# A token-wise transformer tail pipelined over pairs of 128-token blocks

**Trace summary.** How to read it: one execution, slowest core, us unless ns; L and a number is a source line. 1 busy time by engine, 2 the same in 40 slices (tenths; PEclk the granted TensorE clock), 3 DMA queues, 4 the chain that set the end, 5 groups by cost and what they waited for, 6 DMA issues and landing times.

```text
span 3223.2 us, 54186 instructions; the slowest of 8 cores (3196.6 to 3223.2 us)
## 1 busy us (share of the span) xinstructions
PE 2170.7 (67%) x16751; PEld 1208.6 (37%) x16751; DVE 1850.5 (57%) x2388; ACT 1667.8 (52%) x2747; POOL 226.1 (7%) x205
## 2 busy tenths in 40 slices
PE   1566666556778788787878786737567475674855
PEld 0222333233444444444444443415234253341533
DVE  1234455557888988999999998942222222222222
ACT  2234445446677878777888887842222222223222
POOL 0000000000000000000000000000100101101011
PEclk9766767677888778787979785778788787887878
DMA  4000000693000000000000004150101201012011
GB/s 134 28 29 30 24 24 16 89 118 64 31 16 16 31 16 16 24 8 31 2 31 2 31 2 109 54 174 20 61 30 46 75 16 61 30 46 75 16 61 36
DMA packets 41825, 138.56 MB, mean 43 GB/s; under 512 B 4688, under 2 KB 11088, under 8 KB 40016
## 3 DMA queue, kind: packets, MB, share of 16 engines
q1 hardware_dynamic: 39008, 115.40, 10.5%
q0 software_dynamic: 2544, 19.70, 5.2%
HBM read 142.19 MB, written 29.36 MB: 53 GB/s over the span
## 4 chain that ended last, share of the span: by engine, by line
PE 43%; DVE 19%; ACT 14%; issue 13%; DMA 8%; POOL 1%; DVEq 1%; SPq 1%; ACTq 0%; POOLq 0%
DVE ABF L735 10%; PE B L436 8%; PE B L446 7%; PE B L356 5%; PE B L267 4%; PE B L283 4%; PE B L336 3%; ACT GB L556 3%; ACT ATS L563 3%; DMA F4a<-xk 3%; PE B L375 3%; DMA SBF<-g_post 2%; DVE GB L771 1%; PE B L417 1%; ACT YH L491 1%
## 5 line engine op out<-in xcount | busy, mean ns | idle before, releaser
L735 DVE TENSOR_TENSOR_SCAN ABF<-GB,ABF,ONE 128x512 f16<-128x512 f32 x960 | 1153.1, 1265 | 109.4 <-ACT GB L556 88.7
L556 ACT ACTIVATE GB<-B 128x512 f32<-128x512 f32 x1088 | 626.6, 612 | 422.7 <-DVE ABF L735 196.4
L563 ACT ACTIVATE ATS<-B 128x1024 f16<-128x1024 f16 x544 | 565.1, 1039 | 4.7 <-PE B L356 4.5
L356 PE MATMUL B<-I,ABF 128*128 128x128 f16 x4224 | 442.7, 252 | 101.1 <-DVE ABF L735 97.5
L356 PEld LDWEIGHTS B<-I,ABF 128*128 128x128 f16 x4224 | 303.9, 112 | 261.2 <-issue 260.1
L336 PE MATMUL B<-BIG,QTB 64*128 64x512 bf16 x1088 | 314.2, 462 | 102.6 <-ACT GB L556 102.2
L801 DVE TENSOR_TENSOR ATS<-GB 128x256 bf16<-128x256 f32 x256 | 108.9, 426 | 347.9 <-ACT GB L609 334.9
L609 ACT ACTIVATE GB<-B 128x256 f32<-128x256 f32 x256 | 98.1, 383 | 374.4 <-PE B L436 373.8
L375 PE MATMUL B<-ATS,BIG 128*64 128x128 f16 x4224 | 269.1, 255 | 33.2 <-ACT ATS L563 27.7
L436 PE MATMUL B<-HNT,BIG 128*128 128x256 bf16 x2048 | 281.3, 285 | 14.1 <-DVE HNT L783 14.1
L446 PE MATMUL B<-BIG,ATS 128*128 128x512 bf16 x1024 | 260.9, 380 | 0.0
(11 more groups left out here) (112 smaller groups left out, 2019.1 us busy)
## 6 DMA issues: line engine op xcount, KB each, us to landing
SBF<-g_post SPq DMA_DIRECT2D x48, 512.0 KB, 3.7
F4a<-xk SPq DMA_DIRECT2D x40, 512.0 KB, 4.0
F4b<-xk SPq DMA_DIRECT2D x40, 512.0 KB, 4.3
wus<-w_up POOLq DMA_DIRECT2D x8, 1024.0 KB, 33.2
wds<-w_down POOLq DMA_DIRECT2D x8, 1024.0 KB, 44.1
BIG<-wus SPq DMA_DIRECT2D x4, 2048.0 KB, 7.4
BIG<-wds SPq DMA_DIRECT2D x8, 1024.0 KB, 15.6
F4a<-w_in SPq DMA_DIRECT2D x8, 512.0 KB, 3.9
```

Of the source, the lines that this page charges most:

```text
L356: i_ = e.transpose(atp[q % 2][:, hh * 512 + j * 128:hh * 512 + (j + 1) * 128], src, I16[:, :])
L556: e.activation(out=gb[g % 3], in_=banks[2 + g % 3][:, :], func=AF.Sigmoid, scale=-0.125).then_inc(g_done, 1)
L563: e.activation(out=ats[q % 2], in_=atp[q % 2], func=AF.Copy).then_inc(ats_done, 1)
L735: e.tensor_tensor_scan(out=sh[g % 4], data0=gb[g % 3], data1=ONE[:, 0:1].to_broadcast([128, 512]), initial=1.0 if PAIRS[n][2] == 0 else sh ...
```

**Timings so far.**

| what | value |
|---|---|
| time, median of 3 runs | 3228.86 us (3228.11 to 3235.48) |
| the profiled execution, its own time | 3224.7 us |
| its span on the slowest core (core 6), first to last instruction | 3223.2 us |
| spans of the 8 cores | 3196.6 to 3223.2 us |
| mean granted TensorE clock of the cores | 0.779 to 0.791 |
| PE busy, share of the span | 2170.7 us, 67% |
| DVE, ACT, POOL busy | 1850.5, 1667.8, 226.1 us |

**Task.**

```python
mix = jnp.concatenate([y_pool, y_sb], axis=-1) @ w_out[i]
h = h + rms_norm(mix, g_mix_post[i])

m = rms_norm(h, g_mlp_pre[i]) @ w_up[i]
m = jnp.square(jax.nn.relu(m)) @ w_down[i]
h = h + rms_norm(m, g_mlp_post[i])

gate = jax.nn.sigmoid(h @ w_ple_gate[i])
e = rms_norm(p[i] @ w_ple_proj[i], g_ple[i])
h = h + gate * e
```

**Patch.** The token-wise part of each block is cut into small slots. A block's front (F: out projection to transposed MLP input) and its back (B: norm behind the MLP to the store) are lists of slots, each with a planned time in half rounds. Stage t runs the 34 MLP rounds of pair t; in the slots behind the rounds it runs the back of pair t-1 and the front of pair t+1, first block from time 0, second from time 33. Stages go from -1 (front of pair 0 alone) to 8 (back of pair 7 alone). All engines walk the same table; behind round i's own instructions each does its slots of round i. The slots are:

- F: Fl load of yscr and x (SP); Fm0, Fm1 out projection halves (PE, PSUM bank 1, 8 matmuls of 512 columns each); Fe0, Fe1 copies to FB (ACT); Fq sum of squares (ACT); Fr root (POOL: two 128x1 instructions, a power instead of Sqrt); Fx scale by root and gain (DVE); Fa add (POOL); Fs, Fw, Fn sum of squares, root, normalised copy (ACT, POOL, ACT); Fo store of h to the DRAM scratch `hscr` (SP); Ft 8 transposes (PE); Fu copy with gain (DVE); G0 gain row (SP).
- B: Bq, Br, Bx, Ba the same four steps on the MLP output; Bl load of h from `hscr` (SP); Bc cast (ACT); Bt, Bu transposes and copy; Bd load of p, transposed on the host (POOL's DMA queue, with a cast); Bp0, Bp1 projection of p (PE, bank 1, 2 matmuls each); Be0, Be1 copies (ACT); Bs, Bv, By norm of it (ACT, POOL, DVE); Bg0, Bg1 gate halves (PE, bank 1, 8 matmuls each); Bh0, Bh1 sigmoid (ACT); Bm product, Bf last add (POOL); Bo store (SP); G1, G2 gain rows (SP).

At a stage's start ACT and DVE copy the MLP output out of banks 4 to 7 (2 copies of 128x512 each) into the buffers MO. The one ReLU buffer `rC` now takes turns: ReLU of round i waits for the square of round i-1. The norm buffer `hn`, PSUM bank 1, `hB` (back) and `hF` (front) and the gain buffer exist once. Blocks go in reverse order. The Sqrt on ACT and the two transposes of p on PE are gone.

```diff
+B_TIME = {"Bq": 2, "Br": 3, "Bx": 5, "Ba": 6, "Bl": 5.5, "Bc": 9, "Bt": 10, "Bu": 11, "Bp0": 12, "Be0": 13, "Bp1": 14,
+          "Be1": 15, "Bs": 16, "Bv": 17, "Bg0": 20.5, "Bh0": 22, "Bg1": 23, "Bh1": 24, "By": 25, "Bm": 27, "Bf": 30,
+          "Bo": 32, "G1": 0, "G2": 12.5, "Bd": 1}
+F_TIME = {"Fl": 0.5, "Fm0": 3.5, "Fe0": 5, "Fm1": 6.5, "Fe1": 8, "Fq": 8.5, "Fr": 10, "Fx": 12, "Fa": 13, "Fs": 16.2,
+          "Fw": 17, "Fn": 19, "Fo": 16.1, "Ft": 20, "Fu": 21, "G0": 5.2}
+STAGES = range(-1, 9)
+
+
+def stage_side(t):
+
+    out = []
+    for j in range(2):
+        b, f = 2 * (t - 1) + j, 2 * (t + 1) + j
+        if 0 <= b < 16:
+            out += [(v + 33 * j, (k, b)) for k, v in B_TIME.items()]
+        if 0 <= f < 16:
+            out += [(v + 33 * j, (k, f)) for k, v in F_TIME.items()]
+    out.sort(key=lambda x: x[0])
+    rounds = [[] for _ in range(34)]
+    for v, s in out:
+        rounds[int(v / 2)].append(s)
+    return rounds
+
+
+STAGE_SIDE = {t: stage_side(t) for t in STAGES}
+C_ORDER = [s for t in STAGES for part in STAGE_SIDE[t] for s in part]
...
+        FB = GB[:, 0:1024]
+        yhC = GB[:, 1024:1536].bitcast(BF16).rearrange("p (c t) -> p c t", c=8)
+        gainC = SBF[:, :]
+        MO = [ABF[:, :].bitcast(F32), ATS[:, :].bitcast(F32)]
+        upT = [HNT[:, k * 2048:(k + 1) * 2048].rearrange("p (a t) -> p a t", a=8) for k in range(2)]
+        hT = QTB[:, :].rearrange("p (a t) -> p a t", a=8)
+        actT = [DT[:, 0:256], DT[:, 256:512], WPL[:, 0:256], WPL[:, 256:512]]
+        rC = YH[:, 0:512].bitcast(F32)
+        pT = DG[:, :].bitcast(BF16).rearrange("p (a t) -> p a t", a=2)
+        hF, hB = F4
...
+            def into_b1(slot, lhs, rhs, nk):
+                e.wait_ge(b1_free, B1[slot])
...
+                if k in ("Fm0", "Fm1"):
+                    hf = int(k[2])
+                    if b == 0:
+                        e.wait_ge(win_act, 12)
+                        e.wait_ge(win_dve, 12)
+                    e.wait_ge(d_yh, 16 * (b + 1))
+                    into_b1(s, lambda kc: yhC[:, kc, :], lambda kc: WOUT[:, kc, hf * 512:(hf + 1) * 512], 8)
...
+                elif k in ("Ft", "Bt"):
+                    e.wait_ge(c_hn, HN["Fn" if k == "Ft" else "Bc", b] + 1)
...
+                if n >= 2:
+                    e.wait_ge(c_relu, n - 1)
+                for kc in range(8):
+                    i_ = e.matmul(banks[2 + n % 2][:, 0:256], lhsT=WUP[:, kc, fc * 128:(fc + 1) * 128],
...
+                if fc == 0 and t > 0:
+                    e.wait_ge(mo_act, 2 * t)
+                    e.wait_ge(mo_dve, 2 * t)
+                e.wait_ge(c_act, n + 1)
...
+            for t in STAGES:
                 for i in range(34):
...
+                    if 0 <= t < 8:
+                        if i < 32:
+                            up(t, i)
+                        if i >= 2:
+                            down(t, i - 2)
+                    for s in STAGE_SIDE[t][i]:
+                        side(s)
...
+                elif k == "Bc":
+                    to_hn(s)
+                    e.wait_ge(b_sum, b + 1)
+                    e.activation(out=hn, in_=hB[:, :], func=AF.Copy).then_inc(c_hn, 1)
...
+            for t in STAGES:
+                if t >= 1:
+                    e.wait_ge(c_down, 32 * t)
+                    if t == 1:
+                        e.wait_ge(at_done, 2 * NPAIR)
+                    else:
+                        e.wait_ge(b_fin, 2 * t - 2)
                     for hf in range(2):
...
+                        e.activation(out=MO[0][:, hf * 512:(hf + 1) * 512], in_=banks[4 + hf][:, :],
+                                     func=AF.Copy).then_inc(mo_act, 1)
+                for i in range(34):
+                    if 0 <= t < 8 and i < 32:
+                        n = 32 * t + i
+                        e.wait_ge(c_up, n + 1)
+                        if n == 0:
+                            e.wait_ge(d_ys, 16 * 16)
+                            e.wait_ge(d_yp, 16 * 16)
+                        else:
+                            e.wait_ge(c_act, n)
+                        e.activation(out=rC, in_=banks[2 + n % 2][:, 0:256], func=AF.Relu).then_inc(c_relu, 1)
+                    for s in STAGE_SIDE[t][i]:
+                        side(s)
...
+                elif k == "Bx":
+                    e.wait_ge(b_root, b + 1)
+                    e.wait_ge(d_gain, 16 * (GN["G1", b] + 1))
+                    e.scalar_tensor_tensor(out=MO[b % 2], in0=MO[b % 2], scalar=col(8), in1=gainC,
+                                           op0=ALU.mult, op1=ALU.mult).then_inc(b_scaled, 1)
...
+            def root(slot, c, done):
+
+                e.wait_ge(c_hn, HN[slot] + 1)
+                e.tensor_scalar(out=col(c + 1), in0=col(c), scalar1=1.0 / D, scalar2=EPS,
+                                op0=ALU.mult, op1=ALU.add).then_inc(c_ms, 1)
+                n_ms[0] += 1
+                e.wait_ge(c_ms, n_ms[0])
+                e.tensor_tensor(out=col(c + 2), in0=col(c + 1), in1=MH[:, :], op=ALU.pow).then_inc(done, 1)
...
+                elif k == "Ba":
+                    e.wait_ge(b_scaled, b + 1)
+                    e.wait_ge(d_hb, 16 * (b + 1))
+                    e.tensor_tensor(out=hB[:, :], in0=hB[:, :], in1=MO[b % 2], op=ALU.add).then_inc(b_sum, 1)
...
+                if k == "Fl":
+                    if b == 0:
+                        e.wait_ge(d_yp, 16 * 16)
+                        e.wait_ge(d_ys, 16 * 16)
+                        e.wait_ge(s_done, 2 * NPAIR)
+                        e.wait_ge(win_act, 12)
                     else:
...
+                        e.wait_ge(b1_full, B1["Fm1", b - 1] + 1)
+                        e.wait_ge(c_hn, HN["Fn", b - 1] + 1)
+                        e.wait_ge(d_hs, 16 * b)
+                    e.dma_start(out=GB[:, 1024:1536].bitcast(BF16), in_=yscr[mb]).then_inc(d_yh, 16)
+                    e.dma_start(out=hF[:, :], in_=xk[4 * mb * 128:(4 * mb + 1) * 128, :]).then_inc(d_hf, 16)
+                elif k == "Fo":
+                    e.wait_ge(f_sum, b + 1)
+                    e.dma_start(out=hscr[b], in_=hF[:, :]).then_inc(d_hs, 16)
+                elif k == "Bl":
+                    if b == 0:
+                        e.wait_ge(win_dve, 12)
+                    else:
+                        e.wait_ge(d_out, 16 * b)
+                    e.wait_ge(d_hs, 16 * (b + 1))
+                    e.dma_start(out=hB[:, :], in_=hscr[b]).then_inc(d_hb, 16)
+                elif k == "Bo":
+                    e.wait_ge(b_fin, b + 1)
+                    e.dma_start(out=y_out[mb * 128:(mb + 1) * 128, :], in_=hB[:, :]).then_inc(d_out, 16)
+                elif k in ("G0", "G1", "G2"):
+                    row = int(k[1])
+                    n = GN[s]
+                    if n == 0:
+                        e.wait_ge(ysb_done, 16)
+                    else:
+                        last = GAINS[n - 1]
+                        e.wait_ge((f_scaled, b_scaled, b_pscaled)[int(last[0][1])], last[1] + 1)
+                    e.dma_start(out=gainC, in_=g_post[row:row + 1, :].partition_broadcast(128)).then_inc(d_gain, 16)
...
+        d["p_own"] = np.ascontiguousarray(p[0, b][toks].reshape(16, 128, 2, 128).transpose(0, 3, 2, 1).reshape(16, 128, 256))
```

More of the change, by code:

```diff
@@ L81, with places, turns_before @@
 LAST = slots_tail(0)
+B_TIME = {"Bq": 2, "Br": 3, "Bx": 5, "Ba": 6, "Bl": 5.5, "Bc": 9, "Bt": 10, "Bu": 11, "Bp0": 12, "Be0": 13, "Bp1": 14,
[19 more added lines that the diff above has]
+C_ORDER = [s for t in STAGES for part in STAGE_SIDE[t] for s in part]
+def places(kinds):
+    return {s: n for n, s in enumerate([s for s in C_ORDER if s[0] in kinds])}
+HN = places(("Fq", "Fs", "Fn", "Bq", "Bc", "Bs"))
+TP = places(("Ft", "Bt"))
+GN = places(("G0", "G1", "G2"))
+GAINS = [s for s in C_ORDER if s[0] in ("G0", "G1", "G2")]
+def turns_before(slot):
+    return sum(1 for s in C_ORDER[:C_ORDER.index(slot)] if s[0] in ("Ft", "Bt"))
 def bank1_uses():
     out, n = {}, 0
-    for s in FIRST + [s for part in SIDE for s in part] + LAST:
+    for s in FIRST + [s for part in SIDE for s in part] + LAST + C_ORDER:
+        if s[0] in ("Fm0", "Fm1", "Bp0", "Bp1", "Bg0", "Bg1"):
+            out[s] = n
+            n += 1
         if s[0] in ("vm", "wm", "km", "om", "qm", "um", "pm") or (s[0] == "t" and s[2] == 1):
@@ L91, in bank1_uses @@
     return out, n
-B1, NB1 = bank1_uses()
+B1, _ = bank1_uses()
+NB1 = B1["Fm0", 0]
 def build_program():
@@ L415, in pe @@
                     for hf in range(2):
[L416 to L423, removed]
@@ new lines, in dve @@
+            for t in STAGES:
+                if t >= 1:
+                    e.wait_ge(c_down, 32 * t)
+                    if t == 1:
+                        e.wait_ge(av_done, NPAIR)
+                    else:
+                        e.wait_ge(b_fin, 2 * t - 2)
+                    for hf in range(2):
+                        e.tensor_copy(out=MO[1][:, hf * 512:(hf + 1) * 512],
```

(12 more changed lines are left out.)

427 lines of the change are left out of this document (186 added, 241 removed).

**Outcome.** Run time went down by 5.3%.

The change took the time from 3230.6 us (3228.1 to 3235.5) to 3056.7 us (3053.2 to 3073.2): ratio 0.947, 95% interval 0.943 to 0.951. That is faster and inside the range, but 99 us above the 2958 forecast: 174 us were gained, not 273. The profiled execution took 3053.2 us, with a span of 3051.7 on core 1. All rows of after are that core's. (In some executions of the kernels the cores of one die, or of both, show a lower granted clock and the time is some per cent longer; times and ratios here leave those out, and of the one profile that fell in such an execution, the one with both loads early, core 1 is read, which is on the other die.)

A forecast was written before the change was run, and what follows sets the result against it. It took PE as the limit in the MLP rounds and a chain of waits outside. Stages of 39.3 + 67.7 + 6 x 92 + 73 + 60 = 792 us against 1063.6 gave 2958 us, range 2880 to 3060.

The forecast's parts named there:

- PE's work: PE's busy time in a full stage: 32 MLP rounds, projections, gate and transposes, 73.1 us in sum.
- y, G1 and yscr are issued and land 4.2 later: Stage end, after Bf: yscr lands 5.35 us into the next stage, so Fm0 waits 3.6, and 0.2 in mid-stage.
- the clock: Loss from PE's clock falling at waits inside a full stage: 2 us per stage, bounds 0 and 8.
- Bt and Ft: PE's waits ahead of the transposes in a full stage: Bt 3.2 and 5.0 us, Ft 1.3 and 1.9.
- POOL beside DVE: In the rounds, POOL's adds hold up DVE's squares: 2 us a full stage, upper bound 18.8.
- The stages at the ends: Stages that are not full: stage -1 39.3 us, stage 0 67.7, stage 7 73, stage 8 60.
- Hidden after all: Rival: the chain is hidden, waits shrink to some 8 us, stages to 73 to 83; 2874 us, chance 0.15.
- POOL and DVE in full: Rival: POOL and DVE hold each other up in full, stages of 109 us; 3059 us, chance 0.12.
- Clock lower while dense: Rival: clock lower while all cores are dense, a stage about 104 us; 3030 us, chance 0.06.
- Slower: Rival: the clock falls at the waits and doesn't come back, 3383 us; chance 0.03.
- the signs of being wrong: Square far over 0.43 us, DVE idle until a gain row, hscr load over 6 us, or full-stage clock under 0.9.

The follow-up runs named there:

- both loads early: Changed kernel with the loads Fl (yscr and x) and Bl (h from hscr) both issued earlier on SP: 2913.1 us, ratio 0.901.
- the kernel with everything: Changed kernel with loads Fl and Bl issued earlier, the adds and products Fa, Ba, Bm, Bf on DVE, and transposes Bt, Ft one round later: 2834.8 us, ratio 0.873.
- gain row behind: Changed kernel with only the gain row G1 moved, issued behind the two loads of Fl instead of ahead: 3028.4 us, ratio 0.933.
- extra matmuls (15.2): Changed kernel plus 70 unread matmuls (15.2 us) a stage on PE ahead of its waits at Fm0 and Bt, loads as late as before: 3034.1 us, ratio 0.939.
- Fl early: Changed kernel with only the load slot Fl (yscr and x) issued some 11 half rounds earlier: 2999.9 us, ratio 0.927.
- late transposes: Kernel with both loads early, plus PE's transposes Bt and Ft one round later: 2851.9 us, ratio 0.878.
- the last two kernels: Both loads early and transposes one round later, with the adds on POOL (2851.9 us) or on DVE (2834.8 us).

**Why the prediction was right in kind and 99 us short.**

**PE's work** (73.1 a stage) was right: 73.9 in the kernel with everything, less two waits of 0.3, is 73.3. With that figure every full stage splits into work, waits, and a rest. The column "slow" is read from the trace itself: PE's busy time at a granted clock of 0.5, halved, which is what that time lost.

| kernel, core | stage | waits | longest | rest | slow | clock |
|---|---|---|---|---|---|---|
| after, 1 | 108.6 | 25.2 | 6.4 | 10.1 | 9.2 | 0.87 |
| gain row behind, 3 | 102.9 | 19.6 | 5.2 | 10.0 | 9.0 | 0.88 |
| extra matmuls (15.2), 1 | 102.4 | 11.0 | 2.2 | 2.9 | 1.7 | 0.98 |
| Fl early, 2 | 95.0 | 17.5 | 6.0 | 4.2 | 3.5 | 0.93 |
| both early, 1 | 82.2 | 8.0 | 2.2 | 0.9 | 0.0 | 1.00 |
| late transposes, 3 | 74.9 | 1.4 | 0.5 | 0.2 | 0.0 | 1.00 |

**The step that failed first is "y, G1 and yscr are issued and land 4.2 later".** I priced yscr by its row of before, 3.1 us, where the store of y stood ahead of it but no gain row, though my own sentence put both, 1 MB, ahead of it. Bf was late as forecast (it ended 1.33 us into the stage, forecast 1.15), but yscr came 6.0 behind its issue (the median). Fm0 waited 6.4 and 4.0 instead of 3.6 and 0.2: 6.6 us a stage. Moving the gain row alone gave back 4.9 of these, moving Fl all.

**The second is "the clock": I took 2 (bounds 0 to 8), it is 9 to 10.** I had expected a fall at few places and bounded it by three; it falls at all four long waits. In the earlier trace rows PE idled 4.2 us with the clock still at 1.00, and I read that as room; here waits of 3.7 to 6.4 were followed by slow work (8 transposes 1.01 us instead of 0.61, Fm0 3.57 instead of 1.89), and the waits for Ft, 1.7 and 2.6, were not. (One wait of 2.2 was, with the extra matmuls.) The extra matmuls took the rest from 10.1 to 2.9 with every load as late as before, and by the column "slow" 9.2 of the 10.1 and 1.7 of the 2.9 are lost at 1.2 GHz. The last 1 us is not settled.

**Bt and Ft** were right: 3.7 and 5.7 (forecast 3.2 and 5.0), 1.7 and 2.6 (1.3 and 1.9), and Bl behind G0 was the cause of Bt's. The four hand-offs (1.2) were not in the sum.

**POOL beside DVE** was priced at 2. Squares were held up to an add's length, as the rule said, but the slack hid it: 2.1 us in the whole run, and the last two kernels, which differ only in the engine of the adds, have stages of 75.0 and 73.9, so having the adds on POOL costs 1.1 a stage there.

So 92 becomes 73.3 + 25.2 + 10.1 = 108.6. The stages at the ends were 6 over in sum, 3.5 of it in stage 8 (63.5 against 60): there each block's gate, from its first matmul to its last sigmoid, took 8.6 us instead of 7.0, since each half of its matmuls took 3.57.

**The rivals.** *Hidden after all* (2874) didn't happen, but its time is reachable: 2851.9 with two loads, two transposes and the copies behind these moved. My objection to it, that SP's order makes the loads late, was the right one. *POOL and DVE in full* gave nearly the measured time (3059), for a wrong reason; and as the range's upper end of 3060 was taken from it, it is luck that the range holds 3056.7. *Clock lower while dense* is not what made after slow: in the last window above the clock is 1.00 with PE busy 277.5 of 280 us on all but two cores, whose 275.7 are a few records short. The limiter at 13/16 that the prediction names from the Trainium skill (TensorE: Matmul & The Clock Gate, Part 1) doesn't show in that window. It does show in one place: in the profile with both loads early the cores 4 to 7, all of one die, had whole stages at 0.81, here one on core 4, while core 1 had 1.00:

```profile
2358.40:2453.30 94.90, 88.77 (x480) 50.85 (x488) 37.98 (x44) 32.26 (x66) 26.54 (x26) 0.81 0.28 85
```

What sets it off is open. No core of any other profile has this level. *Slower*: the clock came back behind every wait. Of the signs of being wrong two came: the granted clock of a full stage was under 0.9 (0.87 in stage 2), and one group of squares took 686 ns on the mean.

**What to carry to other kernels.**

When a load moves to a new place, price it with what is issued ahead of it on the same queues, not with its time where it ran alone; here 1 MB ahead turned 2.7 us into 6.0. When a chain is laid over a busy engine, look for each slot whether a load can be issued as soon as its buffer is free, and whether the consumer can come a round later: a wait on the bounding engine is paid twice, once as idle time and once as slow clock behind it. Changes of this kind don't add up: with one load early the other's wait stayed or grew, and both together gave more than their sum.

**What was not expected of the hardware.**

Adding 15.2 us of matmuls that nobody reads to a stage of 109 made it 6 us shorter, since PE waited 14 us less and the granted clock stayed at 0.98. A 128x1024 f32 add took 2.35 us on POOL and 1.22 on DVE, and on DVE it left the squares at 425 ns, where the adds on POOL had stretched one group of them to 686 on the mean.
